# Delta rule with every gate applied to rows of results, and the state's part of the output summed by VectorE

### What does this kernel compute?

```python
gam = jnp.cumsum(gc, axis=-1)
decay = jnp.where(incl, jnp.exp(jnp.where(incl, diff, 0.0)), 0.0)      # diff = gam_i - gam_j
a_mat = jnp.where(strict, bc[..., :, None] * jnp.einsum('...id,...jd->...ij', kc, kc) * decay, 0.0)
tinv = lax.linalg.triangular_solve(eye + a_mat, ...)
value = tinv @ (vc * bc[..., None])
kcum = tinv @ (kc * (bc * jnp.exp(gam))[..., None])
qk = jnp.einsum('...id,...jd->...ij', qc, kc) * decay
q_dec = qc * jnp.exp(gam)[..., None]
k_dec = kc * jnp.exp(gam[..., -1:] - gam)[..., None]

def step(s, xs):
    val, kcm, qkm, qd, kd, gl = xs
    u = val - kcm @ s
    o = qd @ s + qkm @ u
    s = s * gl + jnp.swapaxes(kd, -1, -2) @ u
    return s, o
```

### What does the change do?

Keys and queries go into the products with the state as they are, so that two heads with one key head are one product of 256 columns. VectorE multiplies the rows of `ks` by the negative exponential and adds the values; ScalarE scales the rows of `read` into SBUF (`grown`), the output products start a bank of their own accord, and VectorE subtracts the two (`sum`). The turned keys are copied unscaled, and the factor of `kdec` goes into a second scaled copy of the value result (`late_u`). GpSimd's two products and the broadcast loads of the exponential are gone. Of the reciprocals for the late lengths, half of number 12 moves ahead of the stage, and number 13 to its beginning.

```diff
 # TensorE
-                for x in (2, 0):
-                    for j in range(2):
-                        at = 256 * (x == 0) + 128 * j
-                        mm = nc.tensor.matmul(bank_at(w.b, 2)[:, at:at + 128], qkv[:, 2 + j, w.tok], qkv[:, x + j, w.tok],
-                                              start=True, stop=True)
+                for j in range(2):
+                    mm = nc.tensor.matmul(bank_at(w.b, 2).rearrange("p (x j t) -> p x j t", x=2, j=2)[:, :, j],
+                                          qkv[:, 2 + j, w.tok], qkv[:, j:j + 3:2, w.tok], start=True, stop=True)
...
-                    wait_step(pe, c, "pool", job, "kn")
                     prev = tile(w.hg, w.i - 1)
                     wait_step(pe, prev.c, "vec", prev.job, "state")
-                    for j in range(4):
-                        mm = nc.tensor.matmul(bank_at(w.b, 0)[:, col(j)], B["kb"][:, j, :], state[:, j, :], start=True, stop=True)
+                    for a in range(2):
+                        mm = nc.tensor.matmul(bank_at(w.b, 0)[:, 256 * a:256 * a + 256], S.gq[:, 8 * w.hg + 2 + a, w.tok],
+                                              state[:, 2 * a:2 * a + 2, :], start=True, stop=True)
...
-                    wait_step(pe, c, "pool", job, "qdec")
                     out_bank_free(w)
-                    for j in range(4):
-                        mm = nc.tensor.matmul(bank_at(w.b, 1)[:, col(j)], B["qdec"][:, j, :], state[:, j, :], start=j == 0,
-                                              stop=False, skip_group_check=True)
+                    for a in range(2):
+                        mm = nc.tensor.matmul(bank_at(w.b, 1)[:, 256 * a:256 * a + 256], S.gq[:, 8 * w.hg + a, w.tok],
+                                              state[:, 2 * a:2 * a + 2, :], start=True, stop=True)
...
-                wait_step(pe, c, "vec", job, "u")
-                for j in range(4):
-                    mm = nc.tensor.matmul(bank_at(w.b, 2)[:, col(j)], B["kdec"][:, j, :], B["u"][:, j, :], start=True, stop=True)
+                wait_step(pe, c, "vec", job, "late_u")
+                for a in range(2):
+                    mm = nc.tensor.matmul(bank_at(w.b, 2)[:, 256 * a:256 * a + 256], B["kdec"][:, a, :],
+                                          B["kb"][:, 2 * a:2 * a + 2, :], start=True, stop=True)
...
+                wait_step(pe, c, "vec", job, "u")
                 if w.i == 0:
                     out_bank_free(w)
+                else:
+                    wait_step(pe, c, "act", job, "grown")
 # ScalarE
-            def late_keys(w):
...
-                for j in range(4):
-                    k = a_.activation(buf[w.b]["kdec"][:, j, :], bank_at(w.b, 0)[:, 256 + 128 * (j // 2):384 + 128 * (j // 2)],
-                                      ACT.Copy, scale=S.rest[:, w.i, 4 * w.hg + j:4 * w.hg + j + 1])
+            def keys_copied(w):
...
+                done(a_.activation(buf[w.b]["kdec"][:, 0:2, :].rearrange("p a d -> p (a d)"), bank_at(w.b, 0)[:, 256:512],
+                                   ACT.Copy), w.c, "act")
...
+            def grown_read(w):
...
+                wait_step(act, w.c, "pe", w.job, "read")
+                for j in range(4):
+                    k = a_.activation(buf[w.b]["qdec"][:, j, :], heads(bank_at(w.b, 1))[:, j, :], ACT.Copy,
+                                      scale=grown[:, w.i, 4 * w.hg + j:4 * w.hg + j + 1])
             def square(n, c, b, nj, hg, i):
-                wait_step(act, c, "pe", nj, "out")
+                if n is NQ:
+                    wait_step(act, c, "pe", nj, "out")
+                else:
+                    wait_step(act, c, "vec", nj, "sum")
 # VectorE
             def rest(w):
...
-                done(v.tensor_tensor(wide[w.b]["vb"], wide[w.b]["vb"], bank_at(w.b, 0), ALU.subtract), w.c, "vec")
+                for j in range(4):
+                    b = buf[w.b]["vb"][:, j, :]
+                    i = v.scalar_tensor_tensor(out=b, in0=heads(bank_at(w.b, 0))[:, j, :], scalar=grown[:, w.i, 4 * w.hg + j:4 * w.hg + j + 1],
+                                               in1=b, op0=ALU.mult, op1=ALU.add)
...
             def new_values(w):
-                done(v.tensor_tensor(buf[w.b]["u"][:], heads(bank_at(w.b, 0)),
-                                     S.beta[:, w.i, 4 * w.hg:4 * w.hg + 4].unsqueeze(2).broadcast_to([128, 4, 128]), ALU.mult), w.c, "vec")
+                for name, factor in (("kb", S.rest), ("u", S.beta)):
+                    done(v.tensor_tensor(buf[w.b][name][:], heads(bank_at(w.b, 0)),
+                                         factor[:, w.i, 4 * w.hg:4 * w.hg + 4].unsqueeze(2).broadcast_to([128, 4, 128]), ALU.mult), w.c, "vec")
...
+            def sums(w):
+                wait_step(dve, w.c, "pe", w.job, "out")
...
+                o = buf[w.b]["qdec"][:]
+                done(v.tensor_tensor(o, heads(bank_at(w.b, 1)), o, ALU.subtract), w.c, "vec")
...
                 if hg == 0:
                     unit_inverse(12)
+                    unit_inverse(13)
                     unit_length(12)
...
                     new_state(w[i])
-                    if (hg, i) == (0, 0):
-                        unit_inverse(13)
-                        unit_length(13)
                     next(joins, None)
+                    sums(w[i])
                     if w[i + 2]:
                         keys(w[i + 2])
 # GpSimd: grown_keys and its calls are gone
-                done(g.tensor_tensor(over_keys(wide[w.b]["kb"]), q, of(2), ALU.mult), w.c, "pool")
-                done(g.tensor_tensor(q, q, of(0), ALU.mult), w.c, "pool")
```

More of the change, by code:

```diff
@@ L2438, in gdn_in_stage @@
                            blk[:, 2 * BL * BL + BL * BL // 4:], spare[:, 6 * PRE + T:6 * PRE + T + 256])
-        rows, grown = blk[:, 0:128], blk[0:PT * GV, 128:256]
+        rows = blk[:, 0:128]
         sq = S.gq[:, 24:32]
@@ L2515, in _ @@
                 if u == 11:
-                    sp.wait_ge(rows_set, 2)
+                    sp.wait_ge(rows_set, 1)
                     sp.dma_start(blocks.gate_rows[0], rows[0:PT * GV]).then_inc(rows_stored, 16)
-                    sp.dma_start(blocks.gate_rows[1], grown).then_inc(rows_stored, 16)
                     for k in range(2):
@@ L2524, in _ @@
                 if u == 13:
-                    sp.wait_ge(rows_stored, 64)
+                    sp.wait_ge(rows_stored, 48)
                     block_loads(sp, blocks, place, 0)
@@ L2627, in slot_read @@
                 if n == ROWS:
-                    pe.wait_ge(rows_set, 2)
+                    pe.wait_ge(rows_set, 1)
                 if n == KEYS:
@@ L3011, in _ @@
                     v.tensor_tensor(prod[:, 0, HT:T], u2[:], c, ALU.add).then_inc(c12, 1)
+            v.tensor_tensor(S.rest[:, 0:PT, :], S.rest[:, 0:PT, :], S.beta[:, 0:PT, :], ALU.mult)
+            dve.wait_ge(unit_root, 2 * 12 + 1)
+            first = late_root(S, 12)[:, 0:HT]
+            v.reciprocal(first, first)
             dve.wait_ge(unit, 16 - LATE)
@@ L3047, in __init__ @@
     def __init__(self, nc):
-        self.gate_rows = nc.dram_tensor("gate_rows_scratch", [2, PT * GV, 128], F32)
+        self.gate_rows = nc.dram_tensor("gate_rows_scratch", [1, PT * GV, 128], F32)
         self.gates = nc.dram_tensor("block_gates_scratch", [2, 8, PT * GV, BL], F32)
@@ L3167 @@
     "pe": ["vturn", "kk", "turned", "p16", "q16", "s16", "p32", "q32", "s32", "p64", "s64", "ks", "read", "value", "state", "out"],
-    "vec": ["qk", "a", "u16", "t16", "inv16", "u32", "u64", "rest", "u", "state"],
-    "act": ["decay", "vb", "kdec", "t32", "inv32", "low"],
-    "pool": ["gap", "masked", "kn", "qdec"]}
+    "vec": ["qk", "a", "u16", "t16", "inv16", "u32", "u64", "rest", "late_u", "u", "state", "sum"],
+    "act": ["decay", "vb", "keys", "t32", "inv32", "low", "grown"],
+    "pool": ["gap", "masked"]}
 SEQ_STEPS = {
@@ L3269, in gdn_stage @@
         NQ = Counted(S, "gdn_norm_seq", NORM_STEPS)
-        rows_in, t_in, inv_in, grown_in = ([sem(f"gdn_{k}_in{b}") for b in range(2)] for k in ("rows", "t", "inv", "grown"))
+        rows_in, t_in, inv_in = ([sem(f"gdn_{k}_in{b}") for b in range(2)] for k in ("rows", "t", "inv"))
         xn_ready, z_out, gated = sem("gdn_xn_ready"), sem("gdn_z_out"), sem("gdn_gated")
@@ L3283, in gdn_stage @@
         keys_set = lambda hg: 2 + hg
+        grown = S.shared[:, SMALL_AT + 56:SMALL_AT + 120].rearrange("p (i h) -> p i h", h=GV)
+        grown_set = sem("gdn_grown_set")
         Z_PAIR = (3, 2, 3, 3)
@@ L3294, in norm_before, with raw_out @@
             return norm_of(hg, i - 1)
+        def raw_out(n, b, i):
+            return heads(bank_at(b, 1)) if n is NQ or i == 0 else buf[b]["qdec"][:]
         def norm_rows(n):
@@ L3312, in inverse_load @@
                 sp.dma_start(inverse[:, w.b], row(w, INV_AT, 128)).then_inc(inv_in[w.b], 16)
-            def grown_load(w):
-                sp.dma_start(wide[w.b]["qdec"], gam(1, w)).then_inc(grown_in[w.b], 16)
             def ring_load(unit):
```

(101 more changed lines are left out.)

2 lines of the change are left out of this document (removed).

### Where does the old version spend its time?

One profiled execution on the slowest core, in us unless ns is written; L12 is line 12 of the kernel. 1 busy time (PEld: TensorE's weight loads), 2 busy tenths in 40 slices (PEclk: granted clock), 3 DMA queues, 4 the chain that ended last, 5 costly groups with the idle time before them and its releaser, 6 DMA issues. The chain is left out here.

```text
span 2256.9 us, 33164 instructions
## 1 busy us (share of the span) xinstructions
PE 2153.7 (95%) x12586; PEld 1601.4 (71%) x12586; DVE 1007.5 (45%) x1879; ACT 584.6 (26%) x1298; POOL 1125.9 (50%) x1075
## 2 busy tenths in 40 slices
PE   9898999999999999989999889999999999999997
PEld 7675555466777777767776767686767777777776
DVE  5342677336431233158787655454541253213412
ACT  2103577502000000036556343444410100000011
POOL 3212455257663456275576553535346476545652
PEclk9999799999999999999999999999999999999999
DMA  9826000931221221151223424233223112122211
GB/s 331 233 75 196 1 1 3 318 116 56 75 75 75 94 75 56 75 183 65 71 66 83 106 57 134 89 103 94 95 75 117 75 57 86 69 87 75 75 75 42
DMA packets 125912, 216.47 MB, mean 96 GB/s; under 512 B 73602, under 2 KB 96002, under 8 KB 109762
## 3 DMA queue, kind: packets, MB, share of 16 engines
q1 hardware_dynamic: 119234, 197.13, 26.3%
q0 software_dynamic: 3088, 14.03, 1.9%
q10 hardware_dynamic: 3440, 3.25, 0.4%
HBM read 185.08 MB, written 37.55 MB: 99 GB/s over the span
## 5 line engine op out<-in xcount | busy, mean ns | idle before, releaser
L2014 PE MATMUL ps<-xn,ring 128*128 128x288 f32 x768 | 198.8, 407 | 5.4 <-DVE xn L2117 3.2
L2014 PE MATMUL ps<-hid,ring 128*128 128x288 f32 x768 | 192.8, 406 | 0.0
L2014 PEld LDWEIGHTS ps<-xn,ring 128*128 128x128 f32 x768 | 145.3, 190 | 48.4 <-DVE xn L2117 6.0
L2051 ACT ACTIVATE p<-ps 128x288 f32<-128x288 f32 x48 | 19.7, 411 | 597.4 <-PE ps L2014 597.4
L2014 PEld LDWEIGHTS ps<-hid,ring 128*128 128x128 f32 x768 | 145.6, 190 | 40.7 <-ACT p L2051 0.8
L2097 POOL TENSOR_TENSOR prod<-prod,rstd 128x1152 f32<-128x1152 f32 x32 | 83.9, 2623 | 179.5 <-DVE prod L2181 163.2
L3734 PE MATMUL ps<-xn,ring 128*128 128x288 f32 x512 | 146.1, 423 | 4.4 <-PE ps L3839 3.2
L1122 POOL TENSOR_SCALAR ring<-ring,fac 128x128 f32<-128x128 f32 (+2 forms) x96 | 92.3, 979 | 88.0 <-DVE fac L1551 88.0
L2014 PE MATMUL ps<-x_sum,wsum 128*128 128x288 f32 x512 | 130.5, 407 | 3.4 <-DVE x_sum L2121 1.9
L2071 POOL TENSOR_TENSOR wsum<-ring 128x512 f32<-128x512 f32 x64 | 81.9, 1280 | 99.8 <-DMA ring<-in_w_mlp 91.9
L2014 PE MATMUL ps<-hid_sum,wsum 128*128 128x288 f32 x512 | 128.4, 407 | 0.2
(11 more groups left out here) (597 smaller groups left out, 4606.8 us busy)
## 6 DMA issues: line engine op xcount, KB each, us to landing
ring<-in_w_mlp SPq DMA_DIRECT2D x64, 1024.0 KB, 4.8
ring<-in_w_gdn_in SPq DMA_DIRECT2D x16, 1024.0 KB, 4.9
ring<-in_w_nsa_in SPq DMA_DIRECT2D x9, 1024.0 KB, 18.3
ring<-in_w_gdn_z SPq DMA_DIRECT2D x8, 1024.0 KB, 4.9
x<-in_seq_state SPq DMA_DIRECT2D x4, 2048.0 KB
out_seq_state<-x SPq DMA_DIRECT2D x4, 2048.0 KB, 7.1
ring<-in_w_gdn_out SPq DMA_DIRECT2D x8, 1024.0 KB, 5.1
out_win_old<-in_win_rows POOLq DMA_DIRECT2D x1, 8064.0 KB, 46.4
```

The source lines that it names most:

```text
L2014: mm = nc.tensor.matmul(S.ps[:, base + BANK[p], 0:HT], stationary(p, blk.units[pair // 4], pair % 4), moving(blk.kind, p, pair), start=pai ...
```

### How fast was the old version?

| | before |
|---|---|
| time, median of 3 runs | 2259.99 us (2255.21 to 2266.83) |
| profiled execution, its own time | 2258.85 us |
| its span | 2256.9 us |
| granted clock, mean | 0.983 |
| PE busy | 2153.7 us (95%) |
| DVE busy | 1007.5 us (45%) |
| ACT busy | 584.6 us (26%) |
| POOL busy | 1125.9 us (50%) |

### What was expected?

TensorE was taken to bound the delta-rule stage, by columns streamed and new waits. Losses of 19 us less 5 for wider products made 14, less some 2 for the reciprocal: 12 us slower, 2272 us, range 2256 to 2287.

### Did it help?

| | before | after |
|---|---|---|
| time, median | 2259.03 us (5 runs) | 2281.31 us (5 runs, 2279.54 to 2286.01) |
| profiled execution, its own time; span | 2258.85; 2256.9 us | 2286.01; 2284.4 us |
| granted clock, mean | 0.983 | 0.978 |
| delta-rule stage, first value transpose to first product of the output projection | 441.5 us | 465.0 us |

The account below looks back on a forecast made before the run.

Parts of the forecast that it names:

- The sum's delay of square, decay, values and turned keys: End of tile 1, each head group: output sum behind u64 starts square 1.7 us later, delaying the turned keys; 7 us lost.
- Rest held back in tile 3 by the late norm: Tile 3 of each head group: the late norm holds back rest about 1 us, 4 us lost over the groups.
- The wide products: Products with the state: four records of 256 columns take 0.94 us, not 1.06 for eight; 5 us gained on 56 groups.
- The turn's 5 us behind the second value copy: Norm's turn: second scaled value copy, about 0.67 us, stands ahead of the norm's product, 8 times; 5 us lost.
- The 3 us at u16: Tiles 1 and 2: rest as four gated operations makes products behind u16 about 0.4 us later, 8 times; 3 us lost.
- The reciprocal taken from between the tiles: First head group: moving the reciprocal out from between its tiles gains some 2 us.

### Why the prediction had the right side and too small a size

The prediction was 2272 us, 2256 to 2287; the time is 2281.3. It gave 12 us of loss where 22 were measured. What its sum left out is TensorE's granted clock: in the profiled executions the stage is 23.5 us longer, and 10.2 us of that were lost to a lower clock. The other 13 us are close to the forecast 12, which is in part luck, as single terms missed on both sides.

The main cause of the loss is the output sum's place: ScalarE runs one fixed order, the square waits for the sum, and two copies that TensorE needs stand behind the square. TensorE's waits for these two copies grew by 11.3 us in the profiled executions, and six new falls of the clock behind them took 10.2 us of full-speed time. With only those copies (and the decay that goes with one of them) moved ahead of the square, and all the work of the change left in, the ratio to the kernel before fell from 1.0099 to 1.0009 (0.9997 to 1.0022). With the queries' part alone put back as it was, so that there is neither sum nor scaled read, it fell to 1.0015 (1.0002 to 1.0027). The moved copies take away 5.7 us of waits that the kernel before had as well, and that order was not tried there, so the first of the two ratios holds more than the sum's share; the second does not have this fault.

- The sum's delay of square, decay, values and turned keys, forecast as a start 1.7 us later and 7 us in all: the square starts 1.83 us after the output products, the wait in tile 1 went from 0.42 to 2.41 us, and all waits of the turned keys from 5.7 to 14.0. Right, and the largest term, as forecast. Moving this copy alone ahead of the square took the ratio to 1.0030, some 16 us, in which the falls of the clock have a part.
- Rest held back in tile 3 by the late norm, forecast 4 us: the waits of the value products went from 3.4 to 6.7 us. Near in size, but not by the late norm alone: with the queries' part put back, and so no late norm, they were still 4.9, so about half of the growth comes without it.
- The same square also holds up the copy of the sequences' values. That was left out of the sum: TensorE's wait there went from 2.4 to 5.4 us, and moving this copy ahead too took the ratio from 1.0030 to 1.0009.
- The wide products were to give back 5 us. This term of the sum failed. At full clock a group of four records of 256 columns takes 1.03 us against 1.06 for eight of 128, not 0.94; on 56 groups that is 1.7 us. The rate taken from the 288-column products did not carry over. (With 0.94 the sum's own figures, 0.12 us on 56 groups, make 6.7 us, not 5.) The Trainium skill ("TensorE: Matmul & The Clock Gate", section "Wait — 56ns, not 53.3ns?") puts the start-to-start time of matmuls at full clock at their columns by the clock plus some 2.5 ns each; with as many columns in half as many records, four fewer, that leaves 10 ns to gain, an estimate from the page's figure. The trace agrees that it is little, but not in size: it shows 30 ns, and its eight f32 records of 128 columns take 1.06 us, over twice what the page's 55.6 ns a matmul would make.
- The turn's 5 us behind the second value copy: the wait came, 0.6 us 8 times, as forecast, but no time was gained that can be told from the noise when it was taken away. With the state update put back alone (scaled key copies on ScalarE, one value copy on VectorE) the wait was gone and the time was 1.0109 of before (1.0086 to 1.0132), and with the copy for the turned keys moved ahead of the square as well 1.0025 (1.0011 to 1.0040), against 1.0030 without. In the profiled executions the stage did get shorter by 4.5 and 5.0 us at full speed, and 3.4 and 1.7 us more went to the clock. That the clock fell because of the edit is not shown.
- The 3 us at u16: its waits went from 1.1 to 1.7 us only, since TensorE came later from the turned keys; with the turned keys' waits gone they were 3.8.
- The reciprocal taken from between the tiles, 2 us gained: one wait of 3.10 us behind it is gone, and the tile waits 0.42 us one step on instead. Right.
- Not in the sum at all, and the largest miss: the granted clock. It fell to half (1.2 GHz) 10 times in the stage instead of 4, a stretch of double length counted as two, taking 17.0 us of full-speed time instead of 6.8. In tile 1 of the second head group it fell right at the end of the 2.41 us wait, and the next products took 1.91 us instead of 1.03. The Trainium skill (the same page, Part 1, "What's actually happening") says that the slow state is the default and activity releases it; the trace agrees in that each stretch at half clock begins in an idle stretch of TensorE or within 1.3 us of its end. With both copies moved ahead of the square the falls were back at 6.8 us. With products of ones in the waits of the turned keys the falls behind them went, the median was 2277.9 us (ratio 1.0075, 1.0056 to 1.0095), and the stage of the profiled execution was no shorter: two falls came elsewhere, and 2.2 us more were waited at u16. How much of the 22 us is the clock's own stays open.

### What carries over to other kernels?

When a new step is put in front of an operation, look at what stands behind that operation in its engine's fixed order: here the square could come later, as moving it behind the copies showed, and the copies queued behind it could not. Price wider products by records of their own width at full clock. A longer idle stretch of TensorE can also cost clock afterwards, so look at the products behind a wait as well as at the wait. And count waits and clock together before calling a wait free: with 4.9 us of waits taken away the kernel was no faster, while 3.4 us more of its stage went to the clock.

### What did the runs show of the hardware?

Behind idle stretches of 2.41 us the granted clock dropped to half (0.50 in the windows from 1414 to 1417, for instance), in all four head groups. Waits of 1.35 us at the sequence front had a fall behind them in two groups of four, and in all four when the copy for the turned keys stood ahead of the square in ScalarE's order. Waits of 1.21 us (twice) and of 1.90 us before the turned keys of tile 2 had none. So the length of a wait did not settle by itself whether a fall followed. Filling the four longer stretches with products took those falls away and let two come elsewhere in the stage. At full clock four f32 records of 256 columns took 1.03 us, and eight of 128 columns 1.06.
